# The masked products of delta's inverse on Pool instead of DVE, woven among the gathers

### What does this kernel compute?

```python
def gated_delta_rule(q, k, v, g, beta, S0):
    ...
    A = jnp.where(strict, bc[..., :, None] * kk * dec, 0.0) + jnp.eye(L, dtype=q.dtype)
    rhs = jnp.concatenate([(bc * gam)[..., None] * kc, bc[..., None] * vc], axis=-1)
    sol = lax.linalg.triangular_solve(A, rhs, left_side=True, lower=True, unit_diagonal=True)
    ...

def peer(n, w_q, keys, u_tab, v_tab):
    ...
        u = jnp.take(u_tab, e, axis=0)
        act = jax.nn.gelu(jnp.einsum('nkd,nd->nk', u, xb), approximate=False) * gate
        vv = jnp.take(v_tab, e, axis=0)
        return jnp.einsum('nk,nkd->nd', act, vv)
```

### What was edited?

The 66 products by the level masks (14 for each tile of 128, 10 for the tile of 32) leave DVE's program. Pool's program gets a `delta` of its own that makes them, in the same stages as before and with waits for the same semaphores and for `d_nm`, `d_p` and `d_t`, which other engines raise. Tile 0's run on Pool before the first gather. For the others Pool issues gather `kk` and then makes the products that are due up to `stage_at(kk - 5)`.

```diff
@@ block.gpsimd
             pool.memset(state[True][:, :, :], 0.0).then_inc(state_zero, 1)
 
+            def delta(t, g, b):
+                L, NL = rows(t), levels(t)
+                hs = GROUPS[g][1]
+
+                def blocks(lv):
+                    pool.tensor_tensor(ct[0:L, hs, 0:L], nmat[0:L, hs, 0:L],
+                                       lvl[0:L, lv, 0:L].unsqueeze(1).broadcast_to([L, HG, L]), ALU.mult
+                                       ).then_inc(d_ct, 1)
+
+                yield b + 9
+                pool.wait_ge(d_nm, nth(t, g))
+                blocks(0)
+                yield b + 11
+                pool.wait_ge(d_p, nth_level(t, 0, g))
+                pool.wait_ge(d_t, nth_level(t, 0, g))
+                blocks(1)
+                for lv in range(1, NL - 1):
+                    yield b + 9 + 4 * lv
+                    pool.wait_ge(d_p, nth_level(t, lv, g))
+                    blocks(lv + 1)
+
+            def tail(u, b):
+                yield stages
+
+            flow = trunk(delta, tail, ())
+            flow.to(FIRST)
             for kk in range(NS):
                 if kk % TOPK == 0:
                     pool.wait_ge(idx_ready, kk // TOPK + 1)
...
                     in_offset=bass.IndirectOffsetOnAxis(ap=idx[:, kk:kk + 1], axis=0),
                 ).then_inc(row_in[kk % SLOTS], 16)
+                flow.to(stage_at(kk - 5))
 
@@ block.vector, delta
-                def blocks(lv):
-                    dve.tensor_tensor(ct[0:L, hs, 0:L], nmat[0:L, hs, 0:L], each(lvl[0:L, lv, 0:L], L), ALU.mult
-                                      ).then_inc(d_ct, 1)
-
...
                 yield b + 9
-                dve.wait_ge(d_nm, nth(t, g))
-                blocks(0)
                 dve.wait_ge(d_kq, nth(t, g))
...
                 dve.tensor_tensor(tinv[0:L, hs, 0:L], eye, bank(PB)[:, :, 0:L], ALU.subtract).then_inc(d_t, 1)
-                dve.wait_ge(d_t, nth_level(t, 0, g))
-                blocks(1)
-
                 for lv in range(1, NL):
-                    yield b + 9 + 4 * lv
-                    if lv < NL - 1:
-                        dve.wait_ge(d_p, nth_level(t, lv, g))
-                        blocks(lv + 1)
                     yield b + 11 + 4 * lv
```

### Where does the old version spend its time?

One profiled execution on the slowest core, in us unless ns is written; L12 is line 12 of the kernel. 1 busy time (PEld: TensorE's weight loads), 2 busy tenths in 40 slices (PEclk: granted clock), 3 DMA queues, 4 the chain that ended last, 5 costly groups with the idle time before them and its releaser, 6 DMA issues.

```text
span 2275.7 us, 24460 instructions
## 1 busy us (share of the span) xinstructions
PE 1964.3 (86%) x8118; PEld 1273.0 (56%) x8118; DVE 1475.5 (65%) x3379; ACT 851.8 (37%) x2339; POOL 642.5 (28%) x549
## 2 busy tenths in 40 slices
PE   8999988599989789999867657999999977777776
PEld 7888888456645467777645526565453633223321
DVE  4122553289855468449999967887764666776764
ACT  2520231144423176526632314446332343333332
POOL 0000000124333133112234434334432344444442
PEclk8999979889999899999888788999999999999999
DMA  6344412689999799989877899899998999999997
GB/s 213 111 151 153 148 38 97 213 339 341 373 417 417 277 382 331 347 286 326 323 259 289 342 418 409 315 354 350 412 383 336 377 410 421 421 421 421 421 391 299
DMA packets 131250, 724.48 MB, mean 318 GB/s; under 512 B 17408, under 2 KB 26112, under 8 KB 61248
## 3 DMA queue, kind: packets, MB, share of 16 engines
q0 software_dynamic: 78336, 570.46, 63.7%
q1 hardware_dynamic: 52176, 150.38, 18.4%
q10 hardware_dynamic: 624, 2.23, 0.3%
HBM read 713.99 MB, written 8.50 MB: 317 GB/s over the span
## 4 chain that ended last, share of the span: by engine, by line
PE 54%; DVE 20%; DMA 17%; ACT 5%; issue 3%; POOL 1%; SPq 0%; DVEq 0%; ACTq 0%; POOLq 0%
PE ps L999 18%; DMA arena<-in_uv,arena 14%; PE ps L693 11%; PE ps L947 8%; DVE arena L1836 6%; PE ps L874 5%; DVE arena L1851 2%; PE ps L898 2%; DVE arena L1700 2%; PE ps L825 1%; DMA arena<-in_w_out 1%; PE ps L815 1%; PE ps L824 1%; ACT arena L1377 1%; PE ps L896 1%
## 5 line engine op out<-in xcount | busy, mean ns | idle before, releaser
L1416 POOL DMA_INDIRECT arena<-in_uv,arena x544 | 641.3, 1179 | 1460.5 <-PE ps L999 940.7
L999 PE MATMUL ps<-arena 128*128 128x512 f32 (+1 forms) x1768 | 864.7, 628 | 124.1 <-ACT arena L1377 123.8
L1836 DVE CUSTOM_DVE_ANT_0 arena<-arena 128x1024 f32<-128x1024 f32 x544 | 658.8, 1220 | 274.9 <-DMA arena<-in_uv,arena 272.7
L999 PEld LDWEIGHTS ps<-arena 128*128 128x128 f32 (+1 forms) x1768 | 323.0, 194 | 522.8 <-issue 322.5
L1391 ACT ACTIVATE gelu_d<-dots 128x2 f32<-128x2 f32 x272 | 55.5, 204 | 862.1 <-DVE dots L1836 855.3
L947 PE MATMUL ps<-arena 128*128 128x294 f32 (+1 forms) x1152 | 291.8, 412 | 16.6 <-DMA arena<-spill_n 16.6
L947 PEld LDWEIGHTS ps<-arena 128*128 128x128 f32 x1152 | 219.7, 191 | 94.0 <-issue 30.7
L693 PE MATMUL ps<-arena 128*128 128x256 f32 x1152 | 253.2, 383 | 3.0 <-DVE arena L1439 3.0
L693 PEld LDWEIGHTS ps<-arena 128*128 128x128 f32 x1152 | 221.5, 192 | 34.1 <-issue 3.5
L874 PEld LDWEIGHTS ps<-arena 128*128 128x128 f32 x1024 | 134.9, 204 | 40.6 <-issue 14.1
L874 PE MATMUL ps<-arena 128*128 128x128 f32 (+1 forms) x1024 | 137.9, 295 | 19.1 <-DMA arena<-in_w_a 10.1
(11 more groups left out here) (262 smaller groups left out, 1835.1 us busy)
## 6 DMA issues: line engine op xcount, KB each, us to landing
arena<-in_stream SPq DMA_DIRECT2D x144, 512.0 KB
arena<-in_w_a SPq DMA_DIRECT2D x32, 512.0 KB
arena<-in_w_out SPq DMA_DIRECT2D x32, 512.0 KB
arena<-in_w_q SPq DMA_DIRECT2D x32, 512.0 KB
arena<-in_uv,arena POOLq DMA_INDIRECT x544
spill<-arena SPq DMA_DIRECT2D x48, 80.0 KB
arena<-spill SPq DMA_DIRECT2D x2, 1920.0 KB, 16.1
arena<-in_x_t SPq DMA_DIRECT2D x8, 272.0 KB, 4.6
```

Source lines behind the costliest of these rows:

```text
L999: mm = pe.matmul(ps[0:L, half, :], diag[on_pe(k) % NDIAG][:, 0:L], ring[k % SLOTS][:, D + half * 512:D + (half + 1) * 512], start=False, s ...
L1416: pool.indirect_dma_start(out=ring[kk % SLOTS], out_offset=None, in_=a["uv"], in_offset=bass.IndirectOffsetOnAxis(ap=idx[:, kk:kk + 1], ax ...
L1836: ins = dve.tensor_tensor_reduce(ring[s][:, 0:D], ring[s][:, 0:D], n2p if t == NTILE else n2[t % 2], 1.0, 0.0, ALU.mult, ALU.add, dots[k / ...
```

### What were the times without the change?

| what | value |
|---|---|
| time, median of 3 runs | 2272.38 us (2271.37 to 2275.5) |
| time of the profiled execution, its span | 2277.48 us, 2275.7 us |
| mean granted clock of PE (share of full speed) | 0.936 |
| busy PE, DVE, ACT, POOL | 1964.3, 1475.5, 851.8, 642.5 us |
| chain that ended last, by engine | PE 54%, DVE 20%, DMA 17%, ACT 5%, issue 3%, POOL 1% |
| gathers on Pool | 544, 1179 ns each, 641.3 us |
| what ended Pool's waits before a gather | PE's sums 940.7 us of 1460.5 us |

### Faster or slower?

New time over old: 1.0069, so slower.

| kernel | median | runs | ratio to the kernel before (95% interval) |
|---|---|---|---|
| before | 2271.88 us | 4 | |
| products on Pool | 2288.03 us | 4 | 1.0069 (1.0050 to 1.0087) |

The change costs 0.69%, some 16 us. So sizes in microseconds are taken from the ratios, and the traces serve to show where the time goes.

A forecast was written before the change was run, and what follows sets the result against it. It took waits between DVE and PE in tile 0, and PE's row sums elsewhere, to lead the chain. About 1 us and 4.8 us won against 4 to 5 us lost gave about -1 us: 2272 us, between 2261 and 2284 us.

The forecast's parts named there:

- some 43: Busy time DVE loses with 66 products of 0.69 us at most; only 7.4 us of it on the path.
- is free for its other work meanwhile: In tile 0's inverse, DVE can do other work while Pool makes the products; about 1 us gained there.
- the sum of -1 us: Net effect forecast for moving the products to Pool, gains in all tiles set against longer products.
- about 1 us won in tile 0: Tile 0's inverse, before gathers: four products, 2.6 us together, stood on the chain; about 1 us gain expected.
- 4.8 us among the gathers: Other tiles: DVE's products hold 1.2% of 160 us and of 240 us on the chain, 1.9 + 2.9 us.
- 4 to 5 us lost on longer products: Woven tiles, levels 0 and 1: 16 products up to 0.7 us longer, 11 us, a third to half counted.
- the mutual exclusion of Pool's products and DVE's two-input dots: Woven tiles: 52 products each hold DVE 1.4 us and delay the next gather; some 2281 us, chance 0.3.
- a quarter of that reach the path: In the mutual exclusion case, about a quarter of 37 us more on DVE would reach the path.
- an estimate of 1.4 us: Pool's time for a 512-element product, taken as twice DVE's as an upper estimate; at least 0.5 us.
- From level 2 on a product was to be hidden: In the inverse, a product has several stages until PE needs it, so its longer time costs nothing.
- a gather behind it to cost little: On Pool, a gather waiting behind a product costs little, since PE has to free its slot anyway.

### Why was the prediction wrong?

The prediction was no change that counts (2272 us); the kernel became 0.69% slower, some 16 us, and its time lies above the forecast range. The main cause: while Pool makes a masked product, whose two inputs lie in SBUF, a DVE operation whose inputs both lie in SBUF waits until the product is done, and a product likewise waits for such a DVE operation. DVE lost 66 products, 41.2 us by their lengths (the prediction had counted some 43), and its busy time fell by only 0.8 us, from 1475.5 to 1474.7 us, as the rest lasted longer. With 52 products on Pool that nobody reads, added to the kernel before, the time rose by 1.71%; with memsets of about the same length in their place, which write SBUF and read nothing, by 0.24%.

The step that failed is the premise that DVE "is free for its other work meanwhile". With it the sum of -1 us (about 1 us won in tile 0 and 4.8 us among the gathers, 4 to 5 us lost on longer products) put the holding of DVE at nothing.

- **The main price was foreseen, but as the less likely case and with other sizes.** Beside its sum the prediction named the mutual exclusion of Pool's products and DVE's two-input dots (the dot products with the gathered rows), with a chance of 0.3. It let each of the 52 products among the gathers hold DVE for 1.4 us where DVE had been busy for 0.69 us, which makes 37 us more on DVE, and let a quarter of that reach the path, some 9 us. The mechanism is the one that the runs show; the sizes are not. DVE's busy time did not grow, and the loss was still some 16 us. The reading that fits is that time spent on products mostly off the path came back on operations that others wait for, such as the dots; no run shows its price by itself. The Trainium skill's page SBUF — State Buffer, section "SBUF: two separate sides", states the mechanism as an exclusive lock on a shared port pair, held for the whole instruction, between a GpSimd operation that reads SBUF and a DVE operation with two SBUF inputs. The traces agree: a dot of 1.22 us took up to 2.48 us beside a product, a product of 1.27 us up to 2.11 us beside a dot, and subtractions with an input in PSUM stayed at 680 ns. Which of the two goes first can't be read off the recorded starts: one subtraction of two inputs in SBUF was recorded 0.33 us before the product that held it.
- **How much of the held time reaches the path.** The prediction took a quarter. With the 52 unused products DVE was busy 43.3 us longer, 4.3 us of which memsets cause too, and the time rose by 33 us more than with memsets: most of it. In that run DVE kept its own products as well. In the changed kernel DVE is relieved of its products at the same time, and 16 us remain. What the relief alone would be worth was not measured, so the 16 us can't be split into what was held and what was won.
- **Tile 0, which is inverted before the gathers, was to gain about 1 us.** With only its 14 products on Pool the time ratio was 1.0002 (0.9983 to 1.0020), and in the trace PE got the last of the first four products 1.1 us later. Identity minus `ct`, DVE's own use of the first product, stands there twice and took 1.67 us of the chain of waits instead of 0.60 us, as it met the next product: much of the work for which DVE was to be free has two inputs in SBUF.
- **The first products of each inverse among the gathers (levels 0 and 1) were to cost 4 to 5 us because they are longer on Pool.** Their length was about right: 1391 ns in the mean, waits included, against an estimate of 1.4 us, 2.0 times DVE's 687 ns; undisturbed a product took 1.27 us, 1.85 times. (The Trainium skill's page GPSIMD Engine Reference, section 3.1, gives 1.96 for an addition of 2048 elements; the trace is near it.) The reason was not. With these 16 products and tile 0's on Pool the kernel lost 0.36%; with all products on DVE, but PE held back until Pool had made a memset at the same place, it lost 0.07% (interval -0.05 to 0.18%). So a product that is late by about that length is nearly absorbed. What the products block on DVE is not: in the first of these two runs five of the eight large subtractions identity minus `ct`, tile 0's two among them, took 1.75 us instead of 0.68.
- **From level 2 on a product was to be hidden, and a gather behind it to cost little.** The 36 products of these levels, with tile 0's, cost 0.24% (0.04 to 0.44%), about 5 us. Occupying Pool alone, with 52 memsets, costs as much (0.24%, 0.07 to 0.41%), so a term that the sum took as zero was mis-sized by some 5 us. It holds the delayed gathers and some small DVE operations that last longer beside a memset, too. With the products of the higher levels DVE's dots were held as well (1245 ns in the mean instead of 1220), and DVE's busy time fell by 1.6 us although products of 31.9 us, with tile 0's, had left it. How the 0.24% splits between held dots and delayed gathers stays open.
- **That 4.8 us of the products stood on the path before** was read from the chain of waits, and the subtraction was made as if nothing else moved. After the change the dots hold 15.6% of the chain from 460 to 620 us where they held 6.4%, and yet that stretch lost only 1.5 us: a line's share of the chain is neither what its removal wins nor what it costs.

### What carries over to other kernels?

Before moving an elementwise operation from DVE to Pool, list where the inputs of DVE's other operations in that stretch lie. Where they have two inputs in SBUF, the move can free little DVE time: here products of 41.2 us were moved, and DVE's busy time fell by 0.8 us. An unused copy of the operation on the other engine, beside a memset of the same length, separates the blocked operand from the occupied engine in two runs (1.71% and 0.24% here). It does not price the move itself, which cost 0.69%, since DVE keeps its own work in it.

### What did the runs show of the hardware?

- A DVE operation that is held up is shown in the profile as busy for longer, not as idle: dots of up to 2.48 us where 1.27 us was the longest before. Busy time of DVE that stays the same after work has left it is the sign to look for.
- A memset on Pool, which reads nothing, leaves DVE's two-input operations alone: the mean of the 544 dots was 1222 ns beside 52 memsets, 1220 ns without them and 1260 ns beside 52 products. A single dot took 1.75 us beside a memset; it stood behind a small operation that was held.
- A few small operations of one streamed input (casts, shifts and the like, of 16 or 32 elements) did last longer beside the memsets, up to 1.95 us; with them DVE's busy time grew by 4.3 us. In the changed kernel five such operations took 1.24 to 1.96 us as well.
- The profiled executions differ by some 3 us before the changed part is reached (PE's first sums for tile 0 at 295.60 and 292.35 us), so that a gain read from the start of the first gather alone was none.
